# First experts of a mixture-of-experts layer: weight buffers handed back in halves, small matmuls reordered, a wider unread product

### Which function is being tuned?

```python
x = x + mix @ w_out[l]
h2 = rmsnorm(x, norm2[l]).reshape(b * s, d)
x = x + moe_ffn(h2, w_router[l], b_router[l], w_gate_up[l], b_gate_up[l], w_down[l], b_down[l]).reshape(b, s, d)
...
logits = (h @ w_router) + b_router
top_vals, top_idx = lax.top_k(logits, TOP_K)
gates = jax.nn.softmax(top_vals, axis=-1)
...
    gu = xb @ w_gate_up[e] + b_gate_up[e]          # 1024 x 2048 per expert
    g = jnp.minimum(gu[:, ::2], SWIGLU_LIMIT)
    up = jnp.clip(gu[:, 1::2], -SWIGLU_LIMIT, SWIGLU_LIMIT)
    act = g * jax.nn.sigmoid(g * SWIGLU_ALPHA) * (up + 1.0)
    return act @ w_down[e] + b_down[e]             # 1024 x 1024 per expert
```

### What was edited?

The parts of the first expert are reordered, both w_down units are handed back and loaded in halves during expert 0, the picks for experts 2 and 3 go between the two w_down units of expert 1, the last gate/up part of expert 0 is computed bank by bank with a `turn` inside, one of the sums of the residual is begun later, and the second unread product has 256 columns in place of 128.

```diff
@@ -247,7 +247,8 @@
     last_row_in = [sem(f"last_row_in{r}") for r in range(2)]
     last_rows = sem("last_rows")
     last_half_in = sem("last_half_in")
-    dn_half_used, dn_half_in = sem("dn_half_used"), sem("dn_half_in")
+    dn_half_used = sem("dn_half_used")
+    dn_half_in = [sem(f"dn_half_in{u}") for u in range(DN_UNITS)]
     gu_row_used, gu_row_in = sem("gu_row_used"), sem("gu_row_in")
     last_y = [sem(f"last_y{h}") for h in range(2)]
     last_y_sb = [sem(f"last_y_sb{h}") for h in range(2)]
@@ -369,12 +370,11 @@
 
         def first_dn():
 
-            sp.wait_ge(dn_half_used, 1)
-            sp.dma_start(dn[0][:, 0:2 * D], w_dn_v[1, 0][:, 0:2 * D]).then_inc(dn_half_in, 16)
-            sp.wait_ge(dn_used, 1)
-            sp.dma_start(dn[0][:, 2 * D:4 * D], w_dn_v[1, 0][:, 2 * D:4 * D]).then_inc(dn_in[0], 16)
-            sp.wait_ge(dn_used, 2)
-            load_dn(sp, 1, 1)
+            for u in range(DN_UNITS):
+                sp.wait_ge(dn_half_used, u + 1)
+                sp.dma_start(dn[u][:, 0:2 * D], w_dn_v[1, u][:, 0:2 * D]).then_inc(dn_half_in[u], 16)
+                sp.wait_ge(dn_used, u + 1)
+                sp.dma_start(dn[u][:, 2 * D:4 * D], w_dn_v[1, u][:, 2 * D:4 * D]).then_inc(dn_in[u], 16)
 
 
         sp.wait_ge(s["trips_ready"], 1)
@@ -610,11 +610,12 @@
             if begun:
                 a.wait_ge(turned, 2 * i)
             copy(gu_sb[:, 0, :], bank[0][:, :]).then_inc(gu_copied, 1)
-            if last:
+            early = last or not begun
+            if early:
                 sigmoid(i, 0)
             a.wait_ge(gu_used, 2 * GU_UNITS * g + GU_UNITS * (p + 1))
             copy(gu_sb[:, 1, :], bank[1][:, :]).then_inc(gu_copied, 1)
-            if not last:
+            if not early:
                 sigmoid(i, 0)
             sigmoid(i, 1)
             a.wait_ge(scat_ps, i + 1)
@@ -928,7 +929,7 @@
                     v.wait_ge(dn_used, 2 * DN_UNITS * g + DN_UNITS * p)
                 outputs(a, 2 * i + a)
             if p == 1 and more:
-                rows(g + 1)
+                rows(g + 1, banks=(0, 1) if isinstance(g, int) and g == 0 else (3, 0))
 
         v.wait_ge(s["bgu_sb"], 2)
         v.wait_ge(s["trips_ready"], 1)
@@ -1007,7 +1008,7 @@
             if k + 1 < KD:
                 x_chunk(k + 1)
             if k == 0:
-                unread(P)
+                unread(2 * P)
             pe.wait_ge(win_in[k], 16)
             pe.wait_ge(s["xt_sb"], k + 1)
             first, last = k == 0, k == KD - 1
@@ -1170,11 +1171,14 @@
             pe.wait_ge(s["sel_ready"], t + 1)
             mm(bank[3][:, t * E:(t + 1) * E], c("before"), sel[:, t, :], start=t == 0, stop=True).then_inc(s["rank_ps"], 1)
 
+        begun = set()
+
         def begin_sums(t, h):
 
             pe.wait_ge(s["x2_done"], 2 * t + h + 1)
             mm(acc(t, h)[:, :].rearrange("n (p r) -> n r p", r=4), ident, x2[:, t, h * HALF:(h + 1) * HALF].rearrange("n (r p) -> n r p", r=4),
-               start=True, stop=False, skip_group_check=True)
+               start=(t, h) not in begun, stop=False, skip_group_check=True)
+            begun.add((t, h))
 
         def add_biases():
 
@@ -1306,7 +1310,8 @@
             for t in tiles:
                 for h in range(2):
                     ins = mm(acc(t, h)[:, :], scatter[SLOTS * h:SLOTS * (h + 1), t * P:(t + 1) * P], y_sb[SLOTS * h:SLOTS * (h + 1), :],
-                             start=False, stop=False, skip_group_check=True)
+                             start=(t, h) not in begun, stop=False, skip_group_check=True)
+                    begun.add((t, h))
             return ins
 
         def turn(i, a):
@@ -1319,19 +1324,19 @@
                     ins = tr(bank[2 - a][:, at:at + P], by_part[:, j, r], ident)
             ins.then_inc(turned, 1)
 
-        def down(g, p, first=False, second=False):
+        def down(g, p, first=False, second=False, units=range(DN_UNITS)):
 
             i = 2 * g + p
-            for u in range(DN_UNITS):
+            for u in units:
                 pe.wait_ge(act_ready, 2 * i + (u + 1))
-                if u == 0 and second:
-                    pe.wait_ge(dn_half_in, 16)
+                if second:
+                    pe.wait_ge(dn_half_in[u], 16)
                 pe.wait_ge(dn_in[u], 16 * i + 16)
                 for r in range(4):
                     for n in range(2):
                         ins = mm(bank[3][SLOTS * n:SLOTS * (n + 1), :], ae[:, u, r % 2, r // 2, :], dn[u][:, r * D + n * HALF:r * D + (n + 1) * HALF],
                                  start=u == 0 and r == 0, stop=u == DN_UNITS - 1 and r == 3)
-                    if u == 0 and r == 1 and first:
+                    if r == 1 and first:
                         ins.then_inc(dn_half_used, 1)
                 ins.then_inc(dn_used, 1)
 
@@ -1359,6 +1364,20 @@
                              start=False, stop=False, skip_group_check=True)
                 ins.then_inc(last_rows, 1)
 
+        def last_unit_of_first():
+
+            pe.wait_ge(rows_copied, GU_UNITS // 2)
+            pe.wait_ge(gu_in[1], 16)
+            by_part = gu[GU_UNITS - 1][:, :].rearrange("q (r a m h c) -> q r a h m c", r=2, a=2, h=2, c=4)
+            for a in range(2):
+                for r in range(2):
+                    for n in range(2):
+                        ins = mm(bank[a][SLOTS * n:SLOTS * (n + 1), :].rearrange("q (m c) -> q m c", c=4), xe[:, 2 * GU_UNITS - 2 + r, 0, :],
+                                 by_part[:, r, a, n], start=False, stop=r == 1)
+                    if a == 1 and r == 0:
+                        turn(0, 0)
+                ins.then_inc(gu_half if a == 0 else gu_used, 1)
+
         def gates_by_slot(i):
 
             pe.wait_ge(gates_by_token, i + 1)
@@ -1380,36 +1399,42 @@
                 gate_up(g, p, first, parts, range(2))
                 pe.wait_ge(s["first_sb"], 2)
                 first_pick(bank[3], 4).then_inc(rows_ps, 1)
+                gate_up(g, p, first, parts, range(2, 3))
                 pe.wait_ge(s["trips_ready"], 1)
                 first_pick(bank[2], 6).then_inc(rows_ps, 1)
-                gate_up(g, p, first, parts, range(2, 3))
                 bias_columns()
-                gate_up(g, p, first, parts, range(3, GU_UNITS))
+                last_unit_of_first()
                 gates_columns()
+                begin_sums(1, 0)
+                turn(i, 1)
             else:
                 gate_up(g, p, first, parts)
             if last:
                 gates_by_slot(i)
                 turn(i, 1)
             else:
-                for a in range(2):
+                for a in range(2) if not first else ():
                     turn(i, a)
-                    if not first:
-                        ins = scatter_rows(i - 1, range(a, a + 1))
-                        if a == 1:
-                            ins.then_inc(scattered, 1)
+                    ins = scatter_rows(i - 1, range(a, a + 1))
+                    if a == 1:
+                        ins.then_inc(scattered, 1)
             if first:
-                begin_sums(1, 0)
-                begin_sums(1, 1)
                 pe.wait_ge(s["gt_sb"], 1)
-            if p == 1 and more:
+            second = isinstance(i, int) and i == 1
+            if p == 1 and more and not second:
                 pe.wait_ge(hot_ready, g + 1)
                 pick()
                 pe.wait_ge(rows_copied, 2 * g + 3)
             if not last:
                 gates_by_slot(i)
-            if more:
-                down(g, p, first, g == 0 and p == 1 if isinstance(g, int) else False)
+            if second:
+                down(g, p, second=True, units=range(1))
+                pe.wait_ge(hot_ready, 1)
+                pe.wait_ge(turned_read, 4)
+                pick(banks=(0, 1))
+                down(g, p, second=True, units=range(1, DN_UNITS))
+            elif more:
+                down(g, p, first)
             else:
                 last_down(g, p)
 
@@ -1426,6 +1451,7 @@
         for p in range(2):
             iteration(MIXED + 1, p, 4)
         add_biases()
+        begin_sums(1, 1)
         last_but_one = load_count(pe, 1)
         with pe.Fori(MIXED + 2, last_but_one) as g:
             for p in range(2):
```

### Where does the old version spend its time?

How to read it: one execution, slowest core, us unless ns; L and a number is a source line. 1 busy time by engine, 2 the same in 40 slices (tenths; PEclk the granted TensorE clock), 3 DMA queues, 4 the chain that set the end, 5 groups by cost and what they waited for, 6 DMA issues and landing times.

```text
span 1016.9 us, 12015 instructions
## 1 busy us (share of the span) xinstructions
PE 974.1 (96%) x4612; PEld 415.2 (41%) x4612; DVE 209.6 (21%) x504; ACT 124.4 (12%) x268; POOL 100.6 (10%) x184
## 2 busy tenths in 40 slices
PE   9999999999999898998989899999989999899997
PEld 5765534343434343343434343343434343243432
DVE  1484311121212121011212111101212121021212
ACT  1052110111111011001111111101111101001111
POOL 0100101010101011010101001010101001010000
PEclk9999999999999999999989999999999999999999
DMA  7896999999999999999999999999999999999996
GB/s 273 269 415 252 375 418 428 427 428 430 433 432 431 431 429 425 430 434 432 432 432 432 423 428 430 433 429 430 425 431 434 431 432 429 427 428 427 429 418 271
DMA packets 30905, 417.96 MB, mean 411 GB/s; under 512 B 3498, under 2 KB 5942, under 8 KB 11168
## 3 DMA queue, kind: packets, MB, share of 16 engines
q1 hardware_dynamic: 30544, 417.25, 97.7%
q10 hardware_dynamic: 336, 0.34, 0.1%
HBM read 416.52 MB, written 1.06 MB: 411 GB/s over the span
## 4 chain that ended last, share of the span: by engine, by line
PE 64%; DMA 33%; DVE 1%; SPq 1%; issue 1%; POOL 0%; ACT 0%; DVEq 0%
PE bank L1264 25%; PE bank L1332 17%; DMA gu_slot<-in_w_gate_up_dram 16%; DMA dn<-in_w_down_dram 14%; PE bank L1227 6%; PE bank L1308 4%; PE bank L1097 3%; PE bank L1319 3%; DMA gu_slot<-in_w_down_dram 2%; PE bank L1016 2%; PE bank L1017 1%; PE bank L1040 1%; DMA w_in_sb<-in_w_in_dram 1%; PE bank L1367 0%; PE bank L1204 0%
## 5 line engine op out<-in xcount | busy, mean ns | idle before, releaser
L1264 PE MATMUL bank<-gu_slot,xe 128*64 128x512 f32 x2000 | 441.7, 598 | 12.8 <-DMA gu_slot<-in_w_gate_up_dram 12.8
L1264 PEld LDWEIGHTS bank<-gu_slot,xe 128*64 128x64 f32 x2000 | 151.4, 138 | 296.0 <-issue 281.3
L1332 PE MATMUL bank<-dn,ae 128*64 128x512 f32 x992 | 228.9, 613 | 21.5 <-DMA dn<-in_w_down_dram 21.2
L906 DVE TENSOR_TENSOR guf<-bank,b_gu 128x512 f32<-128x512 f32 x64 | 44.0, 688 | 697.0 <-PE bank L1319 697.0
L1332 PEld LDWEIGHTS bank<-dn,ae 128*64 128x64 f32 x992 | 71.1, 140 | 157.7 <-issue 140.0
L508 ACT ACTIVATE gu_sb<-bank 128x512 f32<-128x512 f32 x64 | 38.2, 597 | 414.2 <-PE bank L1264 401.2
L464 POOL COPY pick_now<-picks 128x4 f32 (+2 forms) x47 | 8.9, 189 | 771.8 <-PE bank L1367 759.5
L1308 PE MATMUL bank<-y_sb,scatter 64*128 64x512 f32 x248 | 70.0, 641 | 0.0
L1227 PEld LDWEIGHTS bank<-hot,x 128*128 128x128 f32 x480 | 54.7, 192 | 11.4 <-issue 11.4
L1227 PE MATMUL bank<-hot,x 128*128 128x128 f32 x480 | 57.6, 278 | 0.0
L1319 PEld LDWEIGHTS bank<-const,gu_sb 128*128 128x128 f32 x256 | 35.7, 209 | 48.6 <-ACT gu_sb L508 24.9
(11 more groups left out here) (161 smaller groups left out, 354.6 us busy)
## 6 DMA issues: line engine op xcount, KB each, us to landing
gu_slot<-in_w_gate_up_dram SPq DMA_DIRECT2D x40, 4096.0 KB, 28.5
dn<-in_w_down_dram SPq DMA_DIRECT2D x61, 2048.0 KB, 19.3
gu_slot<-in_w_gate_up_dram SPq DMA_DIRECT2D x44, 2048.0 KB, 20.1
gu_slot<-in_w_gate_up_dram SPq DMA_DIRECT2D x8, 1024.0 KB, 28.1
w_in_sb<-in_w_in_dram SPq DMA_DIRECT2D x8, 384.0 KB, 6.8
gu_slot<-in_w_down_dram SPq DMA_DIRECT2D x3, 1024.0 KB, 19.7
w_in_sb<-in_w_in_dram SPq DMA_DIRECT2D x8, 256.0 KB, 8.1
w_out_sb<-in_w_out_dram SPq DMA_DIRECT2D x1, 2048.0 KB, 14.2
```

The lines of the kernel that those rows point to most:

```text
L906: nc.vector.tensor_tensor(guf[:, :].rearrange("p (j c s) -> p j c s", j=2, c=4), T, bias, ALU.add).then_inc(turned_read, 1)
L1264: ins = mm(bank[n // 2][SLOTS * (n % 2):SLOTS * (n % 2 + 1), :].rearrange("q (m c) -> q m c", c=4), xe[:, 2 * k + r, p, :], by_part[:, r, ...
L1332: ins = mm(bank[3][SLOTS * n:SLOTS * (n + 1), :], ae[:, u, r % 2, r // 2, :], dn[u][:, r * D + n * HALF:r * D + (n + 1) * HALF], start=u = ...
```

### How long did it take before?

| what | value |
| --- | --- |
| median of 3 runs | 1018.8 us (1018.59 to 1018.81) |
| profiled execution | 1018.85 us, its span 1016.9 us |
| TensorE busy | 974.1 us, 96% of the span |
| DMA | 417.96 MB, mean 411 GB/s over the span |
| GB/s in the 40 slices, the first six | 273, 269, 415, 252, 375, 418 |
| GB/s in the slices after those | 423 to 434, but for 418 and 271 in the last two |
| longest-ending chain | PE 64%, DMA 33%, DVE 1% |
| TensorE waits for w_down, whole span | 21.2 us, 12 times |
| TensorE waits for w_gate_up, whole span | 12.8 us, 9 times |
| TensorE waits from 100 to 260 us | 0.3 us for DVE `ae`, 0.3 us for DVE `x` |

### What happened to the run time?

About level: a run takes 0.18% more time than it did.

The change makes the kernel slightly slower. Over 12 runs each, in alternation, the median went from 1018.8 us (1017.79 to 1021.3) to 1021.05 us (1018.67 to 1022.7); the ratio is 1.0018, with a 95% interval of 1.0011 to 1.0026, or about 1.8 us (the two medians lie 2.25 us apart). The forecast was 1017.6 us. The profiled execution of the changed kernel is the longest of its 12 (1022.7 us, span 1020.6 us), so its rows show 1 to 2 us more than is typical.

What follows compares the result with a forecast made beforehand. Loads waiting for TensorE's buffers bound the kernel to about 140 us, then the backlogged DMA queue; 0.7 us from the first expert plus 0.4 us at the start, 1.1 us off 1018.8, gave 1017.6 us, range 1015.9 to 1019.1.

Steps and rivals of the forecast that it cites:

- What sets the end: Whole kernel: until about 140 us loads wait for TensorE's buffers, then a backlog, 12 MB per expert, sets the pace.
- Down begins about 0.9 us sooner: First expert: one of two begun sums, half of 1.88 us, leaves the path; down stops waiting 0.33 us for input.
- The last part comes back 0.64 us later, the third 1.0 us sooner: First expert's gate/up buffers: a turn, half of 1.28 us, delays the last; one pick, half of 2.05 us, leaves before the third.
- The second w_down unit's first half 2.7 us sooner: First expert: first half loaded half a unit (1.8 us) earlier still, 2.7 us in all; backlog swallows most, leaving 0.6 to 0.9.
- Full speed earlier at the start, up to 1 us: Kernel start: wider unread product fills the 0.44 us gap before the first projection; even odds, 0.4 us saved in the mean.
- The strongest counter-case of the prediction: Start and first expert: wider product only delays the first projection, last gate/up part's later return starves the queue; 1019.3 us.

### Why was the prediction wrong?

The main cause of the loss is how expert 0's last gate/up part is computed: by columns, bank by bank, with a turn inside it, so that the gates' transposes behind it come later, and with the tanh ahead of ScalarE's second copy. This alone, put into the kernel before, makes it 1.0054 times as long (1.0042 to 1.0066). With it taken out of the changed kernel, the ratio to the kernel before is 1.0005 (0.9996 to 1.0014); the whole change has 1.0018 (1.0011 to 1.0026).

**What sets the end: right.** The prediction said that up to about 140 us the loads wait for TensorE's buffers, that afterwards a backlog at 430 GB/s sets the pace, and that the end moves by what the loads gain or lose before. In seven profiled kernels the span can be worked out from that of the kernel before: the shift of the last weight load before the experts plus the bytes missing in the 100 us behind it, at 430 GB/s, gives it within about 1 us. In the changed kernel 1.40 MB are missing, 3.3 us. The Trainium skill ("DMA: Bandwidth & Descriptors", section "Bandwidth") has 425 GB/s for a transfer of 16 MB and 341 GB/s for one of 1 MB. Here transfers of 2 MB, queued behind one another, moved 429 to 431 GB/s, close to the first; no run here times a single 1 MB transfer apart.

**"Down begins about 0.9 us sooner": the step that failed.** It subtracted instructions on TensorE alone, and gave no reason for why down (the products with w_down) should stop waiting 0.33 us for its input; its own terms, 0.94 and 0.33 us, would even make 1.27. Down waited for VectorE already before the change (0.33 us), and VectorE does its work in order: first the copy of the gates, for which TensorE must have transposed them, then the activation's input. In the kernel before, and in the changed one with the tanh put back behind the copy, down begins 3.8 us behind those transposes. In the changed kernel they come 1.6 us later, counted from the last weight load before the experts: 0.8 us is still there with the last part computed whole, which is what the picks in two places add, and the turn inside the last part makes the rest. Since ScalarE has its tanh ahead of the second half's copy, another 0.6 us is added. Down began 2.2 us later, with 2.20 us of idle time on TensorE ahead of its second turn. With the tanh alone put back behind the copy down came 0.6 us sooner and the kernel took 1020.15 us (ratio 1.0007, 0.9998 to 1.0016); with the gates' transposes alone moved between the two banks of the last part, the wait was gone although the tanh stayed, and it took 1019.9 us (1.0006, 0.9996 to 1.0016). These two times do not differ by more than their intervals; it is the traces that separate the two causes. The sum that was moved away was no gain on this path: with the last part whole and one sum in place of two ahead of it, down waited 1.09 us for VectorE in place of 0.33.

**"The last part comes back 0.64 us later, the third 1.0 us sooner": mis-sized, both.** Counted in the same way, the last part's load was issued 1.6 us later, the third's 0.3 us sooner. Two picks in two places take 1.16 us each and one makes TensorE wait 0.52 us for VectorE's copy of its result, where both together had taken 2.05 us and the copy was hidden. What the late return costs is best seen in the kernel whose gates were transposed inside the last part: down only 0.3 us later than before, the last part's load 2.1 us later, and 0.46 MB, or 1.1 us, missing. That the load alone makes these 1.1 us is not shown.

**"The second w_down unit's first half 2.7 us sooner": did not come.** It was issued at 140.06 us in place of the unit's 137.28, 2.2 us later counted from the last weight load before the experts, since down began later and ran in part at the slow clock. With the last part computed whole and halves and spread picks kept, the kernel took 1019.58 us (1.0005, 0.9996 to 1.0014), not clearly different from before. What the halves are worth by themselves was not tried.

**"Full speed earlier at the start, up to 1 us": the head start came and was not kept.** The first projection chunk ended 1.8 us sooner, then TensorE waited 1.1 us for weights and 1.4 us for VectorE (0.4 before). The wide product alone, in the kernel before, gave a ratio of 1.0000 (0.9991 to 1.0009). The changed kernel with the narrow product showed the same head start (9.61 us), so it can come without the wide product.

**The price of the idle time was not foreseen.** In the profile of the changed kernel the granted clock fell to 0.50, the 1.2 GHz level, after the 2.2 us of idle time, and down took 8.78 us in place of 7.09. In the changed kernel with the narrow unread product the same idle time left the clock at 1.00 and down at 7.09 us, and this execution still took 1021.5 us, with 0.78 MB (1.8 us) missing: the loss does not need the fall of the clock. How often the clock falls, and what that adds in the mean, stays open. The strongest counter-case of the prediction named the last part's later return, but at 1019.3 us; the in-order chain through VectorE and ScalarE was not in it.

### What carries over to other kernels?

Before subtracting instructions from the busiest engine's path, walk the chain of what the next big stage needs through the helping engines, in their program order: an operation moved a little later on TensorE (here two small transposes) moves everything that an in-order engine has queued behind its result. A copy that hands data to the busiest engine should not stand behind an operation that waits for a third engine. And while buffers feed a queue that has no backlog yet, count in bytes moved: in the profile in which a buffer of 2 MB was handed back 2.1 us late, 1.1 us' worth of bytes was missing, though TensorE was idle for only 0.5 of the 100 us.

### What did the runs show of the hardware?

- A matmul gap of 2.20 us was followed by a granted clock of 0.50 (1.2 GHz) in one profile and by 1.00 in another; one of 3.06 us was followed by windows at 0.62 and 0.52. Two gaps of 0.56 and 1.09 us, close together, left it at 1.00.
- At the start of the kernel TensorE's products take twice their later time (1.22 us against 0.59 for 512 columns) while the granted-clock column shows 1.00, so the column did not show this slow stretch. It ended at about 10 us in the profile of the kernel before, and before 8 us in those of the kernel before with the wide product, of the changed kernel, and of the changed kernel with the narrow product. The Trainium skill ("TensorE: Matmul & The Clock Gate", Part 1) says that the number of slow matmuls at the start differs from run to run of the same kernel; that fits these profiles, which each show one run.
- A store of 16 KB, issued behind queued loads, let the transfer that waits for it go 6.9 us later in one profile (26.07 to 32.98 us) and 10.0 us later in another (25.59 to 35.59 us); in the kernel before it was 8.5 us. ScalarE's squares wait for the same store; in the 10.0 us profile VectorE waited 1.4 us for them and TensorE 1.4 us for VectorE, where both waits were 0.4 us in the kernel before.
